# A hybrid encoder layer with product-key experts: ScalarE's part of the first tile's coefficient build ahead of the query copies, and the third tile's first dots spread over the second tile's build

## The diff under test

ScalarE's work on the first tile's build (e = 0) is placed anew around each query or pick step: it scales the quads made at the previous step and makes x for the next quads ahead of the query's copy, where before both followed the copy. "make" is split into "makex" (ScalarE) and "makey" (VectorE), the latter behind the step. The 64 groups of dots of the first two tiles now end ahead of the last two pick steps, and the 14 groups of the third tile, of which 6 stood ahead of the second tile's build and 8 in it, all stand in it, spread evenly. The second tile's coefficients are made ahead of its split as soon as its dots are done.

```diff
-BUILD_SHARE = (4, 16)
+BUILD_GROUPS = (14, 4)
...
-            if g == 1 and e:
+            if g == 1 and e > 2:
                 out.append(("coef", e - 1))
+            if e == 1 and g == 1:
+                out.append(("coef", 0))
...
-    early = 2 * NGRP + 6
-    out = items[:second] + spread(items[second:mid], every[:2 * NGRP]) + items[mid:] + groups(every[2 * NGRP:early])
+    done = items.index(("pickstep", 1, PASSES[1][0], 1, PICK_STEPS - 2))
+    early = 2 * NGRP
+    out = items[:second] + spread(items[second:done], every[:early]) + items[done:]
...
+        if i in places:
+            upto = QUADS * (places.index(i) + 1) // len(places)
+            step = [("quad", 0, q) for q in range(built, upto)]
+            pending = steps[-1] if steps else []
+            free = max(0, XQ - len(pending))
+            mixed += [("scale",) + q[1:] for q in pending]
+            mixed += [("makex",) + q[1:] for q in step[:free]]
+            mixed.append(it)
+            mixed += [("makey",) + q[1:] for q in step[:free]]
+            mixed += pending
+            mixed += [("take",) + q[1:] for q in pending]
+            for q in step[free:]:
+                mixed += [("makex",) + q[1:], ("makey",) + q[1:]]
+            built = upto
+            steps.append(step)
+            continue
         mixed.append(it)
...
-        if i in places:
-            upto = QUADS * (places.index(i) + 1) // len(places)
-            steps.append([("quad", 0, q) for q in range(built, upto)])
-            built = upto
-            n = len(steps) - 1
-            mixed += [("make",) + q[1:] for q in steps[n]]
-            mixed += [("scale",) + q[1:] for q in steps[n - LAG]] if n >= LAG else []
-            mixed += steps[n - LAG] if n >= LAG else []
-            mixed += [("take",) + q[1:] for q in steps[n - LAG]] if n >= LAG else []
...
-        for e in DENSE[G][1 - G:]:
-            for q in range(QUADS):
-                out.append(("quad", e, q))
-                if (e % 2 * QUADS + q) % BUILD_SHARE[G] == BUILD_SHARE[G] - 1:
-                    take(1)
+        todo = [("quad", e, q) for e in DENSE[G][1 - G:] for q in range(QUADS)]
+        for k, it in enumerate(todo):
+            out.append(it)
+            take(BUILD_GROUPS[G] * (k + 1) // len(todo) - BUILD_GROUPS[G] * k // len(todo))
```

More of the change, by code:

```diff
@@ L37 @@
 ENTRIES = NKEY + 4
-BUILD_SHARE = (4, 16)
+BUILD_GROUPS = (14, 4)
 SLOTS = 8
 XQ = 3
-LAG = 1
 LAG_FROM = 1
@@ L194, in plan @@
             mixed += [("split", 0), ("turnpicks", 0)]
-        if i in places:
-            upto = QUADS * (places.index(i) + 1) // len(places)
-            steps.append([("quad", 0, q) for q in range(built, upto)])
-            built = upto
-            n = len(steps) - 1
-            mixed += [("make",) + q[1:] for q in steps[n]]
-            mixed += [("scale",) + q[1:] for q in steps[n - LAG]] if n >= LAG else []
-            mixed += steps[n - LAG] if n >= LAG else []
-            mixed += [("take",) + q[1:] for q in steps[n - LAG]] if n >= LAG else []
-    for step in steps[-LAG:]:
+    for step in steps[-1:]:
         mixed += [(kind,) + q[1:] for kind in ("scale", "quad", "take") for q in step]
@@ L1702, in _ @@
                     build_copy(it)
-                elif kind == "make":
+                elif kind == "makex":
                     x_quad(("quad",) + it[1:])
@@ L2088, in _ @@
                     late_top(it)
-                elif kind == "make" or (kind == "quad" and it[1]):
+                elif kind == "makey" or (kind == "quad" and it[1]):
                     make_quad(("quad",) + it[1:])
```

## The program it belongs to

```python
qh = (xb @ peer_wq).reshape(PEER_TOKEN_BLOCK, PEER_HEADS, 2, PEER_HALF)
s = jnp.einsum('thcd,ckd->thck', qh, peer_keys)          # 8 heads x 2 x 128 keys
sv, si = lax.top_k(s, PEER_TOPK)                         # 16
cand = sv[:, :, 0, :, None] + sv[:, :, 1, None, :]       # 16 x 16
cidx = si[:, :, 0, :, None] * N_KEYS + si[:, :, 1, None, :]
...
top_s, pos = lax.top_k(cand, PEER_TOPK)
eidx = jnp.take_along_axis(cidx, pos, axis=-1)           # 128 experts a token, of 16384
g = jax.nn.softmax(top_s, axis=-1)
u = jnp.take(peer_u, eidx, axis=0)
act = jax.nn.gelu(jnp.einsum('thkd,td->thk', u, xb), approximate=False)
coef = g * act
vv = jnp.take(peer_v, eidx, axis=0)
return jnp.einsum('thk,thkd->td', coef, vv)
```

## Baseline

| | |
|---|---|
| time, median of 3 runs | 2289.74 us (2285.05 to 2290.74) |
| profiled execution | 2292.47 us, span 2290.7 us |
| TensorE matmuls busy | 1815.9 us (79%) |
| VectorE busy | 1586.2 us (69%) |
| ScalarE busy | 458.3 us (20%) |
| GpSimd busy | 963.1 us (42%) |
| second pass's queries and pick steps with the first tile's build | about 872 to 1130 us |
| second tile's build | about 1168 to 1251 us |
| first streamed stage begins | 1258.21 us |

### Profiler output for the unedited kernel

The page is one execution under the profiler, slowest core; times in us unless marked ns, Lnnn a source line. Parts: engine busy times, 40 slices in busy tenths (PEclk is TensorE's granted clock), DMA queues, the critical chain, the costliest instruction groups (busy, mean ns, idle before and its releaser), DMA issues.

```text
span 2290.7 us, 18609 instructions
## 1 busy us (share of the span) xinstructions
PE 1815.9 (79%) x5999; PEld 1257.8 (55%) x5999; DVE 1586.2 (69%) x3419; ACT 458.3 (20%) x1089; POOL 963.1 (42%) x787
## 2 busy tenths in 40 slices
PE   5969872978778686646235999999985699999999
PEld 2445730446657344434234666666664566666666
DVE  0562879965776754455888997787859976666665
ACT  1231010122222214454435000000026610000000
POOL 0000035733544552322565566555543264454442
PEclk9968985967776898777567999999998899999999
DMA  4503457996866594533576999999993489999998
GB/s 154 184 0 132 144 182 254 349 304 185 263 214 219 181 381 158 177 128 116 165 264 229 395 392 409 409 409 409 401 374 120 138 335 409 409 410 409 409 409 334
DMA packets 234729, 628.03 MB, mean 274 GB/s; under 512 B 62911, under 2 KB 75475, under 8 KB 234624
## 3 DMA queue, kind: packets, MB, share of 16 engines
q0 software_dynamic: 110592, 402.70, 47.4%
q1 hardware_dynamic: 118248, 216.79, 25.9%
q10 hardware_dynamic: 5792, 7.34, 0.9%
HBM read 613.85 MB, written 13.14 MB: 274 GB/s over the span
## 4 chain that ended last, share of the span: by engine, by line
PE 49%; DVE 9%; ACT 4%; POOL 2%; issue 1%; DMA 1%; ACTq 0%; SPq 0%; PEldq 0%; DVEq 0%
PE ps L1288 39%; PE ps L1234 4%; PE ps L1274 3%; DVE rows L1990 3%; PE ps L1214 2%; POOL rows L980 2%; ACT arena L1630 1%; ACT arena L1618 1%; DVE arena L2021 1%; DVE arena L2027 1%; DVE arena L2040 1%; ACT arena L1621 1%; DVE h_rows L2021 1%; PE ps L1247 1%; DVE arena L2025 0%
## 5 line engine op out<-in xcount | busy, mean ns | idle before, releaser
L980 POOL DMA_INDIRECT rows<-in_peer_u_dram,idx x640 | 829.6, 1296 | 1143.7 <-DVE dots L1990 688.2
L1288 PE MATMUL ps<-arena 128*128 128x512 f32 x2048 | 883.2, 594 | 10.3 <-DMA arena<-in_peer_v_dram 7.7
L1990 DVE CUSTOM_DVE_ANT_0 rows<-rows,h_rows 128x1024 f32<-128x1024 f32 x640 | 760.6, 1222 | 179.8 <-DMA rows<-in_peer_u_dram,idx 175.1
L1288 PEld LDWEIGHTS ps<-arena 128*128 128x128 f32 x2048 | 605.0, 295 | 287.5 <-issue 12.5
L1274 PE MATMUL ps<-arena 128*128 128x128 f32 x768 | 146.3, 355 | 174.9 <-ACT arena L1630 168.7
L1274 PEld LDWEIGHTS ps<-arena 128*128 128x128 f32 x768 | 129.8, 257 | 189.3 <-issue 184.7
L2040 DVE SCALAR_TENSOR_TENSOR arena<-rows,dots,arena 128x1024 f32<-128x1024 f32 x128 | 164.4, 1285 | 85.9 <-DMA rows<-in_peer_v_dram,idx 85.1
L980 POOL DMA_INDIRECT rows<-in_peer_v_dram,idx x128 | 129.4, 1011 | 156.2 <-DVE arena L2040 136.9
L1044 PE MATMUL ps<-arena 128*128 128x512 f32 x400 | 180.6, 611 | 13.8 <-DVE gates L1974 12.5
L1234 PE MATMUL ps<-arena 128*128 128x256 f32 (+1 forms) x512 | 159.8, 470 | 2.3 <-ACT arena L1516 2.3
L1044 PEld LDWEIGHTS ps<-arena 128*128 128x128 f32 x400 | 77.7, 197 | 108.0 <-issue 93.5
(11 more groups left out here) (191 smaller groups left out, 1485.8 us busy)
## 6 DMA issues: line engine op xcount, KB each, us to landing
arena<-in_peer_v_dram SPq DMA_DIRECT2D x256, 512.0 KB, 6.8
arena<-in_w_in_dram SPq DMA_DIRECT2D x10, 2048.0 KB, 10.1
arena<-in_peer_wq_dram SPq DMA_DIRECT2D x8, 2048.0 KB, 10.5
rows<-in_peer_u_dram,idx POOLq DMA_INDIRECT x640, 9.0
arena<-in_w_out_dram SPq DMA_DIRECT2D x4, 2048.0 KB, 9.5
arena<-in_cache_k_dram SPq DMA_DIRECT2D x64, 128.0 KB, 6.9
arena<-in_cache_v_dram SPq DMA_DIRECT2D x32, 256.0 KB, 5.2
arena<-in_x_prompt_dram SPq DMA_DIRECT2D x8, 512.0 KB, 6.6
```

The lines of the kernel that those rows point to most:

```text
L980: nc.gpsimd.indirect_dma_start(rows[:, (row + k) % SLOTS, :], None, table[0], bass.IndirectOffsetOnAxis(ap=idx[:, n * GRP + k:n * GRP + k ...
L1288: ins = pe.matmul(bank(2 * s + half), coefs[:, s, :, i], vring[:, n % VRING, 512 * half:512 * (half + 1)], start=(i == 0), stop=False, ski ...
L1990: v.tensor_tensor_reduce(rows[:, r % SLOTS, :], rows[:, r % SLOTS, :], h_rows[:, e % 2, :], 1.0, 0.0, ALU.mult, ALU.add, dots[:, n * GRP + ...
```

## Timing with the edit

The edit saved 3.8% of the run time.

The changed kernel takes 2201.68 us (median of 4 runs, 2200.18 to 2207.25) against 2290.24 us: a ratio of 0.962, 95% interval 0.9595 to 0.9645, or 88.6 us less. The forecast was 2195 us.

The account below looks back on a forecast made before the run. The prediction held no engine full where the change acts: TensorE waits for ScalarE in query steps, and VectorE's work limits the saving. Its sum was 2290 - 80 - 15 = 2195 us, range 2165 to 2225.

Parts of the forecast that it names:

- I take 80 us: Query and pick steps of the second pass: less waiting of TensorE for ScalarE, taking 80 us off.
- The 24 waits of some 5 us: About 24 places between 872 and 1130 us where TensorE waits some 5 us each for ScalarE: 120 us.
- At most 95 us go: Query and pick steps: VectorE's unchanged work alone needs 163 of 258 us, capping the saving at 95 us.
- The wait ahead of the second tile's build, against 29 us more in that build: Second tile's build: TensorE's 37.37 us wait goes, but 24 third-tile dots at 1.22 us add 29 us.
- nearly the same end: Second tile's build: gathers for 56 dots need 104 us at 1.85 us each, giving about the same end.
- I take 15 us off: Second tile's build: wait removed, third tile's dots added, second tile's last dots moved ahead; together 15 us less.
- The way to slower that was named: VectorE and ScalarE still pace query steps, saving nothing; gathers at 2.6 us hold build 146 us: 2302 us; slower 0.03.

## Looking back

### Why the prediction was nearly right, and where it was wrong

**The main cause: ScalarE scaled a quad's one-hots behind the query's copy, and TensorE waited for it.** A quad is four tokens of the first tile's build; its one-hots x and y are made in one query step and multiplied by TensorE in the next. Each engine runs its own list in order. In the kernel before, ScalarE's turn in a query step was: copy the query, make x for the next quads, scale y of the quads made a step earlier. TensorE could multiply these quads only after that, and the next query stood behind them. Scaling them ahead of the copy puts this work under the query's matmuls. This order alone, with all dots where they were, took the kernel from 2290.22 to 2200.03 us: 90.2 us, where the whole change gives 88.6 us. The forecast had the awaited quads' one-hots both made and scaled behind the copy; only the scaling was. Its place carries most of the gain: with x made behind the copy again and only the scaling ahead of it, TensorE waited 48.8 us in the stretch, against 47.1 us in the changed kernel, and the time was 2211.0 us. The Trainium skill, "PSUM — Partial Sum Buffer", section "Engine vs sequencer instructions", calls the queues of ScalarE and VectorE strict FIFO; the traces agree, as ScalarE's new order alone moved TensorE's waits in the query and pick steps from 119.0 to 52.2 us with ScalarE's busy time there at 131.71 and 126.27 us.

**"I take 80 us" for the query and pick steps, as less of TensorE's waiting there: right in kind, too small.** The stretch went from 268.6 to 172.0 us, 96.6 us. The 24 waits of some 5 us were there, 119.0 us in all, and 71.9 us of them went. The other 24.9 us are matmul time, which the sum left out: with fewer waits TensorE's granted clock in the stretch rose from 0.75 to 0.84, and from 890 to 930 us, where it was busy for 40.00 of 40.00 us, it was 1.00, the 2.4 GHz level. A query's 16 records took 5.33 us there, and up to 7.34 us in the kernel before. The Trainium skill, "TensorE: Matmul & The Clock Gate", section "What's actually happening", names two levels, 1.2 GHz for an idle array and 2.4 GHz for a busy one; the trace agrees, with 0.50 in the wait ahead of the second tile's build and 1.00 in the full stretch.

**"At most 95 us go", as VectorE's own work stays: the bound was mis-sized.** It took VectorE's share from one window (31.51 of 50 us). Over the whole stretch VectorE was busy 152.43 of 268.6 us, so up to 116 us were open; 110.8 us of them were waits for TensorE's scores, which fell to 16.5 us. The idea behind it held: in the pick steps from 1000 to 1050 us VectorE is now busy 46.98 of 50 us, and there the gain ends.

**The wait ahead of the second tile's build, against 29 us more in that build: right.** The wait went from 37.37 to 0.68 us, and the build with the way to the stream grew from 90.70 to 117.45 us, 26.8 us; VectorE's busy time in it grew by 27.0 us. (Of the 26.8 us, 2.9 us are a longer wait for the first streamed `peer_v` rows, 10.60 against 7.72 us.) The gathers, for which the forecast had nearly the same end, did not pace it: VectorE's only wait in the build is 7.0 us at its start, for ScalarE's copy.

**"I take 15 us off" for the dots, whose first two tiles now end ahead of the last two pick steps while the third tile's go into the build: this step failed.** On top of ScalarE's order the moved dots made the kernel no faster (2200.03 us without them, 2201.68 us with them), and alone they made it slower, 2304.49 against 2290.22 us. The forecast took the nearer end as free. These dots are spread by cost over the whole second pass, so a nearer end makes them denser everywhere: between the layer norm and the first residual add of the output projection VectorE had 24 dots and not 20, and the add started at 836.77 us and not 816.95 us. There VectorE also waited for gathered rows: 14.3 us in all from 770 us to the queries, 4.6 us before. With the old places kept up to the first query, and the rest of the change as it is, such waits are 8.6 us, the add starts at 816.28 us and the kernel takes 2189.6 us. So the places of the dots are shown as the cause; how much of the delay is the dots' own time and how much the gathers' was not separated. What the forecast traded, the removed wait against the longer build, was sound: with the early places left alone the moved dots are worth 2200.03 - 2189.6 = 10.4 us, not 15. The denser spread costs 2201.68 - 2189.6 = 12.1 us by the medians, 20.3 us in the two profiled executions.

**The way to slower that was named**, query steps still paced by VectorE and ScalarE and a build of 146 us held by the gathers, did not come: the steps lost 96.6 us, and VectorE had no wait for gathered rows in the build. (Its price of 2302 us comes to 2304 us by the rows: 146 us in place of the 131.8 us from the end of the pick steps to the stream.)

That the total came out within 7 us is partly luck, since the misses offset each other: 10 us too little for ScalarE's order, 17 us too much for the dots.

The streamed stage kept its length, as forecast: 1032.5 us from its start to the end before, 1033.7 us after.

### What to carry to other kernels

When an engine at half load ends the waits of another, look at what it does just ahead of the awaited instruction: here the same work, one place earlier in its list, was worth 90 us. When an end point of evenly spread filler work is moved, look at every stage it is spread over; here a denser spread, with four more dots of 1.22 us ahead of one residual add, cost 12 us by the medians. And price closed holes by the clock too: a query's matmuls took up to 7.34 us between waits and 5.33 us in a row.

### What was not expected

Closing holes in the query and pick steps gave back 24.9 us of TensorE's busy time besides 71.9 us of waits, about a quarter of the gain in that stretch. And a shift of one group of 4 dots, out of 64 groups, showed alike in every kernel: the first residual add started at 816.95, 818.02 and 816.28 us in the three with the old places, and at 836.77, 836.40 and 835.38 us in the three with the new.
